# First norm and RG-LRU phase in another order

### Which function is being tuned?

```python
hn = rmsnorm(h, norm_g[0, 0])
xb, y = split(hn @ a_w_in)                      # 1536 columns each
xc = sum(conv_w[j] * shift(xb, 3 - j) for j in range(4)) + conv_b
r = sigmoid(blockdiag(w_ra) @ xc + b_ra)
i = sigmoid(blockdiag(w_ix) @ xc + b_ix)
log_a = -8 * r * softplus(-lambda)
rec[t] = exp(log_a) * rec[t - 1] + sqrt(1 - exp(2 * log_a)) * i * xc
h = h + (rec * gelu(y)) @ a_w_out
```

### What does the change do?

x is loaded in two halves, and the first weight unit too. The squares of x are made by ScalarE and summed over the tiles by eight matmuls, right behind the first half; the sum of squares on GpSimd is left out for this first norm, and the inverse root moves from j = 1 to j = 0. The softplus chain is cut in two: the exponential ahead of everything on VectorE, the logarithm behind half j = 2. The convolution's first tap (with the bias) moves from VectorE to ScalarE, one tile per activation. The gates' ScalarE work is cut into sigmoids (behind the half in GATES_AT) and decays (one half later), with a weight split between them. The positions of convolution, gates, recurrence and gelu are new.

```diff
@@ -47,9 +47,11 @@
 RT = 12
 GT = 3
 
-CONV_AT = (3, 5, 10, 12)
-GATES_AT = (7, 10, 12, 15)
-RECUR_AT = (10, 12, 15, 21)
+TAP_AT = (3, 5, 9, 11)
+CONV_AT = (4, 6, 10, 12)
+GATES_AT = (6, 8, 12, 14)
+RECUR_AT = (11, 13, 16, 18)
+GELU_AT = {16: (0, 1), 17: (2,), 19: (3,), 21: (4,), 23: (5,)}
 FINISH_AT = (18, 21, 22)
 RAW = 4
 SPLIT = 4
@@ -239,7 +241,10 @@
         lo_made = sem("lo_made")
         half_used = sem("half_used")
         consts_in = sem("consts_in")
-        x_in = sem("x_in")
+        x_in = [sem(f"x_in{i}") for i in range(2)]
+        first_half_in = sem("first_half_in")
+        squares_made = sem("squares_made")
+        tap_made = sem("tap_made")
         pool_const = sem("pool_const")
         h_half = sem("h_half")
         h_written = sem("h_written")
@@ -601,12 +606,20 @@
 
                     sp.wait_ge(lo_made, 2 * (unit - RAW) + 2 + 2 * row_step * it)
                 src = ins[kind]
+                if unit == 0:
+                    half = size // 2
+                    sp.dma_start(raw[0][:, 0:half], src[row, :, 0:half]).then_inc(first_half_in, 16)
+                    sp.wait_ge(x_in[0], 16)
+                    sp.dma_start(raw[0][:, half:size], src[row, :, half:size]).then_inc(raw_loaded[0], 16)
+                    sp.wait_ge(x_in[1], 16)
+                    return
                 if row_step:
                     src = src[bass.ds(row + row_step * it, 1)].rearrange("a p n -> p (a n)")
                 else:
                     src = src[row]
                 sp.dma_start(raw[unit % RAW][:, 0:size], src).then_inc(raw_loaded[unit % RAW], 16)
 
+            sp.dma_start(vec[:, :], ins["vec"]).then_inc(consts_in, 16)
             unit = 0
             while unit < len(units):
                 run = 1
@@ -623,8 +636,6 @@
                 else:
                     for j in range(run):
                         load(unit + j)
-                        if unit + j == 0:
-                            sp.wait_ge(x_in, 16)
                     unit += run
                     if unit == RAW and phase_of("rglru"):
                         sp.dma_start(gate_w[:, :, :], ins["gate_w"]).then_inc(gate_w_in, 16)
@@ -808,7 +819,6 @@
                 pool.wait_ge(ca_used, 4)
                 load_m(3)
 
-            sum_squares(0, lambda m: pool.wait_ge(x_in, 16))
             for ph in phases:
                 if ph["kind"] == "rglru":
                     rglru_phase(ph)
@@ -830,8 +840,8 @@
 
         @block.scalar
         def _(act):
-            act.dma_start(vec[:, :], ins["vec"]).then_inc(consts_in, 16)
-            act.dma_start(h[:, :, :], ins["x"]).then_inc(x_in, 16)
+            for i in range(2):
+                act.dma_start(h[:, 4 * i:4 * i + 4, :], ins["x"][:, 4 * i:4 * i + 4, :]).then_inc(x_in[i], 16)
 
 
             def split_hi(half, it=0):
@@ -840,7 +850,10 @@
                     return
                 n, s, r = half_size(half), half % SPLIT, half // 2 % RAW
                 c = half % 2
-                act.wait_ge(raw_loaded[r], 16 * (half // (2 * RAW) + 1) + 16 * it)
+                if half == 0:
+                    act.wait_ge(first_half_in, 16)
+                else:
+                    act.wait_ge(raw_loaded[r], 16 * (half // (2 * RAW) + 1) + 16 * it)
                 if half >= SPLIT:
                     act.wait_ge(half_used, half - SPLIT + 1 + 2 * BODY * it)
                 act.activation(w_hi[s][:, 0:n], raw[r][:, c * n:(c + 1) * n], ACT.Copy).then_inc(hi_made, 1)
@@ -959,10 +972,22 @@
             def rglru_phase(ph):
                 half0 = 2 * ph["u0"]
 
-                def gates(g):
-
-
-                    r, i, rt = r_s[g % 2], i_s[g % 2], root_s[g % 2]
+                def first_tap(g):
+
+
+                    slot = GT * (g % 2)
+                    act.wait_ge(xb_made, (GT * g + GT + 1) // 2)
+                    if g >= 2:
+                        act.wait_ge(gates_done, g - 1)
+                        act.wait_ge(ix_made, 2 * g - 3)
+                    for q in range(GT):
+                        act.activation(xc[:, slot + q, :], xb[:, slot + q, 1:1 + T], ACT.Identity, bias=gain("conv_b", GT * g + q),
+                                       scale=gain("conv_0", GT * g + q)).then_inc(tap_made, 1)
+
+                def sigmoids(g):
+
+
+                    r, i = r_s[g % 2], i_s[g % 2]
                     act.wait_ge(gates_done, g + 1)
                     if g >= 2:
                         act.wait_ge(rec_scanned, GT * (g - 1))
@@ -973,6 +998,11 @@
                         n = GT + q
                         act.activation(i[:, q, :], bank[5 + n // 2][:, n % 2 * T:(n % 2 + 1) * T], ACT.Sigmoid,
                                        bias=gain("b_ix", GT * g + q)).then_inc(sigm_made, 1)
+
+                def decays(g):
+
+
+                    r, rt = r_s[g % 2], root_s[g % 2]
                     if g == 0:
                         act.wait_ge(sp4_made, 1)
                     act.wait_ge(sigm_made, 2 * GT * g + GT)
@@ -997,15 +1027,18 @@
 
                 for j in range(2 * RT):
                     split_hi(half0 + j + SPLIT)
-                    if j == 1:
+                    if j == 0:
                         root(ph["norm"])
-                    if j > RT and j % 2:
-                        u = (j - RT) // 2
+                    if j in TAP_AT:
+                        first_tap(TAP_AT.index(j))
+                    if j in GATES_AT:
+                        sigmoids(GATES_AT.index(j))
+                    if j - 1 in GATES_AT:
+                        decays(GATES_AT.index(j - 1))
+                    for u in GELU_AT.get(j, ()):
                         act.wait_ge(y_scaled, u + 1)
                         y = y_gelu[:, 2 * u:2 * u + 2, :]
                         act.activation(y, y, ACT.Gelu_apprx_tanh).then_inc(y_made, 1)
-                    if j in GATES_AT:
-                        gates(GATES_AT.index(j))
                     if j in FINISH_AT:
                         hi_of_rec(FINISH_AT.index(j))
                 hi_of_rec(3)
@@ -1198,13 +1231,16 @@
                     act.wait_ge(gated, mp + 1)
                     act.activation(out_hi[:, 2 * mp:2 * mp + 2, :], u_s[:, 2 * mp:2 * mp + 2, :], ACT.Copy).then_inc(outhi_made, 1)
                 project(ph, half0 + 16, 1)
-            act.wait_ge(x_in, 16)
+            split_hi(0)
             act.wait_ge(consts_in, 16)
             for m in range(KT):
+                if m % 4 == 0:
+                    act.wait_ge(x_in[m // 4], 16)
                 make_hg_hi(phases[0]["gain"], m)
-                if m == 0:
-                    split_hi(0)
-            for half in range(1, SPLIT):
+            split_hi(1)
+            for i in range(2):
+                act.activation(y_gelu[:, 4 * i:4 * i + 4, :], h[:, 4 * i:4 * i + 4, :], ACT.Square).then_inc(squares_made, 1)
+            for half in range(2, SPLIT):
                 split_hi(half)
             for ph in phases:
                 if ph["kind"] == "ffn":
@@ -1433,14 +1469,16 @@
                 own(dve.tensor_scalar(tiny_i[:, 0:n], tiny_i[:, 0:n], 23, None, ALU.logical_shift_left))
                 own(dve.scalar_tensor_tensor(out_ap, p, 1.0, tiny_i[:, 0:n].bitcast(F32), ALU.add, ALU.mult))
 
-            def softplus_lambda():
+            def softplus_lambda(part):
 
 
                 lam = vec[:, VEC["lam"][0]:VEC["lam"][0] + RT]
                 a, e, s, s2, p = (t[:, 0:RT] for t in (tiny[3], tiny[4], tiny[3], tiny[0], tiny[1]))
-                own(dve.tensor_scalar(a, lam, -1.0, None, ALU.mult))
-                own(dve.tensor_tensor(a, a, lam, ALU.min))
-                exp_tiny(e, a, RT)
+                if part == 0:
+                    own(dve.tensor_scalar(a, lam, -1.0, None, ALU.mult))
+                    own(dve.tensor_tensor(a, a, lam, ALU.min))
+                    exp_tiny(e, a, RT)
+                    return
                 own(dve.tensor_scalar(s, e, 2.0, None, ALU.add))
                 own(dve.reciprocal(s, s))
                 own(dve.tensor_tensor(s, s, e, ALU.mult))
@@ -1459,15 +1497,13 @@
                 def conv(g):
 
                     slot = GT * (g % 2)
-                    for j in range(4):
+                    dve.wait_ge(tap_made, GT * g + GT)
+                    for j in range(1, 4):
                         for q in range(GT):
                             m = GT * g + q
                             x = xb[:, slot + q, 1 + j:1 + j + T]
                             o = xc[:, slot + q, :]
-                            if j == 0:
-                                last = dve.tensor_scalar(o, x, gain("conv_0", m), gain("conv_b", m), ALU.mult, ALU.add)
-                            else:
-                                last = dve.scalar_tensor_tensor(o, x, gain(f"conv_{j}", m), o, ALU.mult, ALU.add)
+                            last = dve.scalar_tensor_tensor(o, x, gain(f"conv_{j}", m), o, ALU.mult, ALU.add)
                             if q < GT - 1:
                                 steps[0] += 1
```

(28 more changed lines are left out.)

### Where does the old version spend its time?

The page is one execution under the profiler, slowest core; times in us unless marked ns, Lnnn a source line. Parts: engine busy times, 40 slices in busy tenths (PEclk is TensorE's granted clock), DMA queues, the critical chain, the costliest instruction groups (busy, mean ns, idle before and its releaser), DMA issues. The chain is left out here.

```text
span 1883.1 us, 32526 instructions
## 1 busy us (share of the span) xinstructions
PE 1766.4 (94%) x13218; PEld 1673.2 (89%) x13218; DVE 1336.6 (71%) x1691; ACT 857.2 (46%) x1118; POOL 356.8 (19%) x327
## 2 busy tenths in 40 slices
PE   6959999997987999979999999999999999989999
PEld 6858998797976999869998888999899989879998
DVE  7877878788567777887875766666666665586663
ACT  4755444344346444434445325544354444355442
POOL 3223000206620300142002213000300035530000
PEclk9989999998979999999999999999999999999999
DMA  7225558456410467854564543556445644425561
GB/s 283 89 91 182 207 188 284 161 172 206 146 46 1 162 229 241 283 172 148 178 229 151 213 138 133 178 180 220 159 160 187 219 154 170 161 74 176 185 233 48
DMA packets 60795, 321.89 MB, mean 171 GB/s; under 512 B 7440, under 2 KB 20304, under 8 KB 30352
## 3 DMA queue, kind: packets, MB, share of 16 engines
q1 hardware_dynamic: 37296, 286.47, 42.9%
q10 hardware_dynamic: 18864, 21.74, 3.7%
q0 software_dynamic: 4528, 12.19, 1.9%
HBM read 309.16 MB, written 10.09 MB: 170 GB/s over the span
## 5 line engine op out<-in xcount | busy, mean ns | idle before, releaser
L1237 DVE TENSOR_TENSOR w_lo<-raw,w_hi 128x1024 fp32r<-128x1024 f32 (+2 forms) x516 | 683.8, 1330 | 332.0 <-ACT w_hi L846 330.6
L846 ACT ACTIVATE w_hi<-raw 128x1024 fp32r<-128x1024 f32 (+2 forms) x516 | 561.3, 1095 | 687.9 <-PE bank L1972 399.5
L1970 PE MATMUL bank<-hg_hi,w_hi 128*128 128x256 f32 (+1 forms) x2672 | 768.7, 288 | 41.0 <-DVE w_lo L1237 22.7
L1971 PE MATMUL bank<-hg_lo,w_hi 128*128 128x256 f32 (+1 forms) x2672 | 760.5, 285 | 0.0
L1972 PE MATMUL bank<-hg_hi,w_lo 128*128 128x256 f32 (+1 forms) x2672 | 760.4, 285 | 0.0
L1970 PEld LDWEIGHTS bank<-hg_hi,w_hi 128*128 128x128 f32 (+1 forms) x2672 | 514.4, 193 | 49.9 <-issue 16.5
L1971 PEld LDWEIGHTS bank<-hg_lo,w_hi 128*128 128x128 f32 (+1 forms) x2672 | 515.0, 193 | 0.3
L1972 PEld LDWEIGHTS bank<-hg_hi,w_lo 128*128 128x128 f32 (+1 forms) x2672 | 514.8, 193 | 0.0
L1976 PE MATMUL bank<-hid,w_hi 128*128 128x512 f32 x1056 | 375.2, 397 | 0.6 <-DVE hid L1388 0.4
L1977 PE MATMUL bank<-hid,w_lo 128*128 128x256 f32 x1056 | 300.1, 284 | 0.0
L1976 PEld LDWEIGHTS bank<-hid,w_hi 128*128 128x128 f32 x1056 | 200.1, 190 | 48.1 <-issue 1.0
(11 more groups left out here) (377 smaller groups left out, 2017.7 us busy)
## 6 DMA issues: line engine op xcount, KB each, us to landing
raw<-in_w SPq DMA_DIRECT2D x187, 1024.0 KB, 4.8
raw<-in_w SPq DMA_DIRECT2D x48, 1408.0 KB, 6.1
raw<-in_q SPq DMA_DIRECT2D x14, 768.0 KB, 4.3
raw<-in_w SPq DMA_DIRECT2D x8, 768.0 KB, 4.2
b_rows<-in_s_b_rows ACTq DMA_DIRECT2D x8, 512.0 KB, 5.1
l_rows<-s_powers ACTq DMA_DIRECT2D x64, 64.0 KB, 6.0
s_ca<-cp_s ACTq DMA_DIRECT2D x8, 512.0 KB, 4.2
s_ba<-ba_s ACTq DMA_DIRECT2D x8, 512.0 KB, 3.0
```

The source lines that it names most:

```text
L846: act.activation(w_hi[s][:, 0:n], raw[r][:, c * n:(c + 1) * n], ACT.Copy).then_inc(hi_made, 1)
L1237: dve.tensor_tensor(w_lo[s][:, 0:n], raw[r][:, c * n:(c + 1) * n], w_hi[s][:, 0:n].bitcast(F32), ALU.subtract).then_inc(lo_made, 1)
L1970: pe.matmul(psum, w_hi_ap, x_hi_ap, start=first, stop=False, **kw)
L1971: pe.matmul(psum, w_hi_ap, x_lo_ap, start=False, stop=False, **kw)
```

### How fast was the old version?

| | |
|---|---|
| median of 3 runs | 1889.27 us (1884.92 to 1890.38) |
| profiled execution, its own time | 1885.09 us |
| span of its profile | 1883.1 us |
| PE busy | 1766.4 us (94%) |
| DVE busy | 1336.6 us (71%) |
| ACT busy | 857.2 us (46%) |
| POOL busy | 356.8 us (19%) |
| PE, DVE, ACT busy from 80 to 100 us | 18.20, 18.08, 12.41 us, granted clock 0.91 |
| the same from 100 to 120 us | 12.29, 14.33, 15.66 us, granted clock 0.83 |
| the same from 120 to 140 us | 8.55, 17.62, 7.35 us, granted clock 0.81 |

### Did it help?

New time over old: 1.0043, so close to no change.

The changed kernel takes 1896.57 us (median of 6 runs, 1893.72 to 1901.33), the kernel before 1889.31 us (1883.93 to 1891.23, 6 runs): a ratio of 1.0043, 95% interval 1.0030 to 1.0056. It is 0.43% slower, and the time lies outside the predicted range.

The account below looks back on a forecast made before the run. It took TensorE's wait for operands to bound the front, and VectorE and ScalarE in program order the rest of the phase. Terms of -5, -7, +8 and -3 us gave about -7: 1882 us, range 1866 to 1893.

Parts of the forecast that it names:

- The front, "5 us earlier": Start of the kernel: softplus partly run while x arrives, squares off GpSimd, halved loads; first group's convolution done 5 us earlier.
- TensorE's wait before the third gates, 8 us: Middle: second group's sigmoids, tap and decay precede the split before the third convolution; TensorE waits 8 us, eating the front's gain.
- -7 for the late wait: Middle: cutting gate work in two shortens ScalarE's longest block, taking most of a late 7.7 us wait off; booked as -7.
- VectorE and ScalarE hold this phase: After the front: VectorE and ScalarE, each in program order, hold the phase; TensorE waits 11.4 us for the last scaled tile.
- -3 at the end: Phase end: last recurrence three halves earlier and grouped table loads bring the last scaled tile 3 to 4 us earlier.
- VectorE's total hardly falls: Whole sum: given as the reason why the terms come to only about -7 us.
- ScalarE take just as much tap work as VectorE gives: Middle: four first convolution taps go to ScalarE, which takes as much as VectorE gives.
- The case named for the other side: Strongest opposing case: ScalarE's blocks delay third and fourth groups by 8 us each, recurrences come later, 1896 us; slower 0.22.

### Why was the prediction wrong?

It forecast 1882 us (1866 to 1893); the kernel takes 1896.57 us, a ratio of 1.0043.

- **The front, "5 us earlier": right.** The first convolution ended at 43.12 us before and at 39.16 us with the change, 4.0 us earlier. With the front alone changed (x and first weights in two loads, squares on ScalarE, softplus in two parts) the kernel took 1883.84 us, 0.25% less than before.
- **TensorE's wait before the third gates, 8 us: right in place, and nearly in size.** It is 9.7 us, because the third convolution stands in VectorE's order behind a weight half that ScalarE splits only after the taps and the second group's decays.
- **"-7 for the late wait": the first step that failed.** Dividing ScalarE's gate work was to take most of a late 7.7 us wait of TensorE for weights off, and that was booked as a gain. The wait only broke up: behind the start, TensorE's waits for low parts of weights are 9.1 us before, the longest 7.7, and 9.1 us after, the longest 3.9. All of TensorE's waits in the first 160 us add up to 36.2 us before (22.2 + 11.4 + 2.4 + 0.2) and 39.0 us after (13.8 + 10.5 + 9.1 + 5.6): what was cut came back elsewhere. The prediction had itself said that VectorE and ScalarE hold this phase, and still added up waits of TensorE.
- **TensorE's clock: a term that the sum didn't have.** Its mean granted clock over the first 160 us fell from 0.93 to 0.90. From the front alone to the whole change, the same 910 matmuls up to the phase's end took 144.30 us of TensorE's busy time instead of 139.17.
- **"-3 at the end": failed, with the wrong sign.** The last scaled y tile came 6.3 us later (145.03 against 138.74 us), not 3 to 4 us earlier. Moving the last recurrence three halves forward in the list moved its start from 126.99 to 128.33 us: the third recurrence, one half later in the list, had slid from 100.90 to 115.45 us behind the splits.
- **"VectorE's total hardly falls": wrong way of counting.** It fell by 12.6 us over the kernel, and this didn't help: VectorE's waits for the high parts of weights rose from 16.0 us before, and 22.1 us with the front alone, to 37.4 us. Their sum doesn't tell the time by itself either: with the front alone VectorE waits longer than before and the kernel is faster. Nor does ScalarE take just as much tap work as VectorE gives: three taps take it 1.59 us and had taken VectorE 1.06.
- The case named for the other side was that ScalarE's blocks hold up the third and the fourth group by 8 us each, for 1896 us; slower had a chance of 0.22. Its mechanism is what happened, in other sizes: the third recurrence began 14.6 us later and the fourth 1.3 us. That its price came so near the measured time is in part luck.

**The main cause** is the new order inside the phase (new places, the tap on ScalarE, divided gate work), which costs 0.68%, about 13 us (1883.84 us with the front alone, 1896.57 us with all of the change). ScalarE now has, in one line, taps that wait for VectorE's tiles, a 6.0 us block of decays, and only then the next weight split; and VectorE has behind that split the third convolution and the first recurrence, and behind the split after the fourth group's decays the third recurrence. Each waits for the other. Taking those three pieces of VectorE's work out from behind the splits, and nothing else, gave 1891.65 us (ratio 1.0002): 0.41% back by the ratios, 0.21% by the medians, with VectorE's waits for high parts at 32.9 us. Moving the first recurrence alone gave nothing (1898.99 us), since the gates took over as the thing that ScalarE waits for. Moving the third convolution alone gave 1893.19 us, a ratio of 1.0022, and with the third recurrence 1889.30 us, a ratio of 1.0016. So this ring makes a part of the loss, not all of it.

With the old places of convolution, gates, recurrence and gelu, but tap and divided gate work kept, the kernel took 1891.87 us (ratio 1.0016), still 0.41% above the front alone: there the taps wait 9.70 us and hold the second decays and a split back. With the tap alone put back on VectorE and the new places kept it took 1896.08 us, no measurable difference. Which of tap and divided gate work makes the part that the places don't, whether the two only cost together, and what the gelu between the fourth sigmoids and decays adds there, stays open: divided gate work without the tap in the old places wasn't run.

The Trainium skill's page "Perfetto Trace Analysis", section "Optimizing Scalar/DVE Operations", says that breaking up instructions may let work complete sooner where ScalarE or VectorE cause bubbles elsewhere without being full, and that moving work to ScalarE may make sense if VectorE is full. Here the divided block and the moved tap came with more waiting on VectorE, 30.1 us for high parts of weights in the old places against 22.1 us with the front alone, and 37.4 us in the new places. The Trainium skill's page "PSUM — Partial Sum Buffer", section "Engine vs sequencer instructions", has the queues of ScalarE and VectorE as strictly first in, first out; the trace agrees, with VectorE idle for 8.72 us ahead of a split while later work whose inputs were ready stood behind it (GpSimd had finished the first recurrence's input at 57.66 us, and VectorE began it at 80.11).

### What carries over to other kernels?

Where engines work in program order, look at each pair of hand-overs as a ring: work given from a busy engine to a less busy one lowers the busy engine's time and can still add waits on both sides, so ask who stands behind what and not only how much work moves. Before a long block is divided or moved, list what stands behind it on the engine that receives its results. If two chains start behind the same item, moving one can leave the other in the way: here the first recurrence moved alone gained nothing, the third convolution alone 0.21%. A wait that is cut isn't a gain until the time of the engine that holds the phase falls: two waits of together 9.1 us, the longer of them 7.7, became three of together 9.1. And take apart a change that has a front and a middle: here the front alone was faster by 0.25%, and the whole was slower by 0.43%.

### What did the runs show of the hardware?

- TensorE's granted clock made identical work differ by 2.6 us. The change and a kernel like it, with only the third convolution one half earlier on VectorE, have the same instructions up to half 9. In both TensorE stood idle about 3.5 us ahead of the first gates; then the 28 gate matmuls took 6.31 us in the one and 8.93 us in the other (first the change):

```profile
39.21 6.31 PE L2159 MATMUL bank<-xc,gate_w 128*128 128x256 f32 x28 [3.54 <-DVE xc L1506]
```

```profile
39.52 8.93 PE L2159 MATMUL bank<-xc,gate_w 128*128 128x256 f32 x28 [3.56 <-DVE xc L1506]
```

  The stretch from 38 to 44 us of each (busy time of each engine, then the clock), first the change:

```profile
38.00:44.00 6.00, 4.79 (x22) 4.25 (x23) 3.40 (x6) 3.06 (x5) 0.00 (x0) 1.00 0.39 134
```

```profile
38.00:44.00 6.00, 4.49 (x11) 3.59 (x12) 3.37 (x7) 2.75 (x5) 0.00 (x0) 0.50 0.34 123
```

  The clock is 1.00 (2.4 GHz) in one and 0.50 (1.2 GHz) in the other, so one profiled end of a phase can be off by 3 us here, and the medians decide. The change's profile is the exception: in the six other profiles with about 3.5 us idle ahead of these gates they took 8.91 to 9.16 us. Where TensorE did not idle there (the kernel before, the front alone, the change with the old places) they took 6.20 us at a clock of 1.00. So this new wait, for which the prediction had no term, comes with a slower TensorE in most of the profiles.
- At the idle stretch before the third gates the clock is low too. In the change's stretch from 70 to 80 us, with TensorE busy 1.49 us of 10, the granted clock is 0.58; before, with TensorE busy 9.44 us of 10, it was 1.00.
- Three taps (128x256) took ScalarE 1.59 us and had taken VectorE 1.06 us.
